# Expert choice in a diffusion layer: scores transposed to one expert per partition, lists built from 128 slot numbers

**Profiler page.** One profiled execution on the slowest core, in us unless ns is written; L12 is line 12 of the kernel. 1 busy time (PEld: TensorE's weight loads), 2 busy tenths in 40 slices (PEclk: granted clock), 3 DMA queues, 4 the chain that ended last, 5 costly groups with the idle time before them and its releaser, 6 DMA issues. The chain is left out here.

```text
span 3234.5 us, 53278 instructions
## 1 busy us (share of the span) xinstructions
PE 2813.3 (87%) x20047; PEld 2495.5 (77%) x20047; DVE 1841.6 (57%) x3831; ACT 1206.3 (37%) x2126; POOL 759.5 (23%) x1203
## 2 busy tenths in 40 slices
PE   6999999878999687869983399999999999999970
PEld 2888788656777576758872399999999999999970
DVE  6666433235555688834546656666666666666635
ACT  3522133213555444323330244444444444444422
POOL 4243000016554446710010001111111111111111
PEclk8999999988999898979985599999999999999995
DMA  7377622438886313143322445555555555555528
GB/s 294 91 244 223 202 89 96 161 89 196 190 197 135 114 42 102 50 139 116 107 112 85 158 157 184 184 183 183 183 183 183 183 183 183 183 183 183 183 54 344
DMA packets 325567, 514.01 MB, mean 159 GB/s; under 512 B 57818, under 2 KB 215650, under 8 KB 323842
## 3 DMA queue, kind: packets, MB, share of 16 engines
q1 hardware_dynamic: 293042, 410.18, 40.1%
q0 software_dynamic: 20256, 67.65, 7.8%
q10 hardware_dynamic: 12096, 33.94, 2.8%
HBM read 404.96 MB, written 122.52 MB: 163 GB/s over the span
## 5 line engine op out<-in xcount | busy, mean ns | idle before, releaser
L2698 DVE TENSOR_TENSOR ex_wlow<-ex_w,ex_whigh 128x2048 fp32r<-128x2048 f32 x192 | 440.1, 2292 | 159.3 <-ACT ex_whigh L2638 159.1
L2638 ACT ACTIVATE ex_whigh<-ex_w 128x2048 fp32r<-128x2048 f32 x192 | 367.0, 1912 | 253.2 <-DMA ex_w<-in_w_up 141.5
L2518 POOL DMA_INDIRECT ff_rows<-ex_YR,ex_sel_out x32 | 82.3, 2572 | 1079.6 <-DVE ex_YC L2690 1074.8
L2526 PE MATMUL ex_Y<-ex_hs_high,ex_whigh 128*128 128x272 f32 x1024 | 302.3, 295 | 17.1 <-DVE ex_hs_low L2714 17.1
L2526 PE MATMUL ex_G<-ex_xs_high,ex_whigh 128*128 128x272 f32 x1024 | 301.1, 294 | 2.3 <-DVE ex_xs_low L2682 2.3
L2528 PE MATMUL ex_G<-ex_xs_high,ex_wlow 128*128 128x272 f32 x1024 | 297.4, 290 | 0.0
L2526 PE MATMUL ex_U<-ex_xs_high,ex_whigh 128*128 128x272 f32 x1024 | 296.9, 290 | 0.0
L2528 PE MATMUL ex_U<-ex_xs_high,ex_wlow 128*128 128x272 f32 x1024 | 296.6, 290 | 0.0
L2528 PE MATMUL ex_Y<-ex_hs_high,ex_wlow 128*128 128x272 f32 x1024 | 296.5, 290 | 0.0
L2527 PE MATMUL ex_G<-ex_xs_low,ex_whigh 128*128 128x272 f32 x1024 | 295.3, 288 | 0.0
L2527 PE MATMUL ex_U<-ex_xs_low,ex_whigh 128*128 128x272 f32 x1024 | 294.9, 288 | 0.0
(11 more groups left out here) (386 smaller groups left out, 7335.8 us busy)
## 6 DMA issues: line engine op xcount, KB each, us to landing
ex_w<-in_w_gate SPq DMA_DIRECT2D x64, 1024.0 KB, 5.3
ex_w<-in_w_up SPq DMA_DIRECT2D x64, 1024.0 KB, 7.7
ex_w<-in_w_down SPq DMA_DIRECT2D x64, 1024.0 KB, 7.0
hg_rows<-hg_pool_rows SPq DMA_DIRECT2D x68, 256.0 KB, 2.9
hp_w<-in_ada_w SPq DMA_DIRECT2D x64, 256.0 KB, 3.7
at_k_high<-key_parts SPq DMA_DIRECT2D x64, 256.0 KB, 4.2
hg_pool_rows<-hp_res ACTq DMA_DIRECT2D x34, 384.0 KB, 2.5
hp_w<-in_w_in SPq DMA_DIRECT2D x48, 256.0 KB, 3.1
```

What stands on the lines that cost most here:

```text
L2518: pool.indirect_dma_start(ff_d, bass.IndirectOffsetOnAxis(ap=sel_out[0:n, i:i + 1], axis=0), src, None, compute_op=ALU.add).then_inc(s_sc, 16)
L2526: nc.tensor.matmul(out, wh, xh, start=start, stop=False)
L2638: nc.scalar.activation(h, v, ACT.Copy).then_inc(s_high, 1)
L2698: nc.vector.tensor_tensor(l, v, h, ALU.subtract).then_inc(s_low, 1)
```

**Old kernel.**

| what | us |
|---|---|
| median of 3 runs | 3240.25 |
| lowest and highest run | 3238.38, 3246.21 |
| the profiled execution, own time | 3236.21 |
| its span in the trace | 3234.5 |
| first and last instruction of the 30 rounds on VectorE (start) | 1691.03, 1750.37 |
| start of the first one-hot compare, start of the last list copy | 1758.52, 1814.21 |
| first issue of a weight load in `experts` | 1817.10 |

**Reference program.**

```python
def _expert_choice_ffn(u, w_router_l, w_gate_l, w_up_l, w_down_l):
    B, N, D = u.shape
    cap = EC_CAPACITY_FACTOR * N // N_EXPERTS
    aff = jax.nn.softmax(jnp.einsum('bnd,de->ben', u, w_router_l).astype(jnp.float32), axis=1)
    gate, idx = lax.top_k(aff, cap)
    xs = jax.vmap(lambda ub, ib: ub[ib])(u, idx)
    hid = jax.nn.silu(jnp.einsum('becd,edf->becf', xs, w_gate_l)) * jnp.einsum('becd,edf->becf', xs, w_up_l)
    out = jnp.einsum('becf,efd->becd', hid, w_down_l) * gate[..., None].astype(u.dtype)
    return jax.vmap(lambda ob, ib: jnp.zeros((N, D), ob.dtype).at[ib.reshape(-1)].add(ob.reshape(-1, D)))(out, idx)
...
def reference(...):
...
        u = rms_norm(x, norm_pre_ffn[l]) * (1 + sc2) + sh2
        ff = _expert_choice_ffn(u, w_router[l], w_gate[l], w_up[l], w_down[l])
        x = x + g2 * rms_norm(ff, norm_post_ffn[l])
```

**Modification.** The scores are transposed by TensorE, so that a partition of `spread` holds one expert (of one of eight tiles, 256 values on a row); the context tile is transposed to 16 partitions. A candidate is then one scalar per partition. In each round VectorE compares the row with that scalar and sums the result in the same instruction (`accum_out`), and TensorE adds the sums of the partitions that hold the same expert, by a product with the 128 x 128 matrix `alike` in fp32r. The bit is set or cleared by two instructions on two columns. After 30 rounds the thresholds are transposed back. For the lists the one-hot matrix has 128 columns and not 256; places from 128 on are lowered by 128, and the payload is written to the first or the second half of `halves` (ten columns), by the place.

```diff
--- before.py
+++ after.py
@@ -2258,22 +2258,26 @@
     BITS = 30
     NP = 5
     with Mem(nc) as m:
-        thr = m.sb("ch_thr", [P, 2 * E_N], I32)
-        cand = m.sb("ch_cand", [P, 2 * E_N], I32)
-        inc = m.sb("ch_inc", [P, 2 * E_N], I32)
-        one, sixteen, before = m.sb("ch_one", [P, P], BF16), m.sb("ch_16", [P, P], BF16), m.sb("ch_before", [P, P], BF16)
+        thr = m.sb("ch_thr", [P, 2 * E_N])
+        cand, cut = m.sb("ch_cand", [P, 2], I32), m.sb("ch_cut", [P, 2], I32)
+        spread, over = m.sb("ch_spread", [P, 3, P]), m.sb("ch_over", [P, 3 * P], BF16)
+        same, alike = m.sb("ch_same", [P, E_N]), m.sb("ch_alike", [P, 2, 8, E_N], F32R)
+        part, wide = m.sb("ch_part", [P, 2, 2], F32R), m.sb("ch_wide", [P, 2, P])
+        one, before = m.sb("ch_one", [P, P], BF16), m.sb("ch_before", [P, P], BF16)
         mask, eq, chosen = (m.sb("ch_" + x, [P, TILES, E_N], BF16) for x in ("mask", "eq", "chosen"))
         need = m.sb("ch_need", [P, 2 * E_N])
         t0, place = m.sb("ch_t0", [P, TILES, E_N]), m.sb("ch_place", [P, TILES, E_N])
-        slot = m.sb("ch_slot", [P, CAP_LAT], BF16)
-        OH = m.sb("ch_OH", [P, 2, TILES, CAP_LAT], BF16)
+        slot = m.sb("ch_slot", [P, P], BF16)
+        OH = m.sb("ch_OH", [P, 2, TILES, P], BF16)
         pay = m.sb("ch_pay", [P, TILES, E_N, NP], BF16)
+        halves = m.sb("ch_halves", [P, TILES, E_N, 2 * NP], BF16)
         lists = m.sb("ch_lists", [P, 3, E_N, NP])
         rowf = m.sb("ch_rowf", [P, 3, E_N])
-        pc, pp = m.ps("ch_pc"), m.ps("ch_pp")
+        pc, pp, pt = m.ps("ch_pc"), m.ps("ch_pp"), m.ps("ch_pt")
         pl = [m.ps(f"ch_pl{i}") for i in range(2)]
         sem = lambda x: m.sem("ch_" + x)
         s_k, s_cst, s_m, s_cnt, s_d, s_pre, s_oh, s_l, s_le = map(sem, ("k", "cst", "m", "cnt", "d", "pre", "oh", "l", "le"))
+        s_sp, s_wide, s_back = map(sem, ("sp", "wide", "back"))
         zero = m.sb("ch_zero", [P, D])
         s_z, s_zo = sem("z"), sem("zo")
         with nc.Block() as block:
@@ -2288,9 +2292,8 @@
             def _(pool):
                 nc.gpsimd.memset(zero[:, :], 0.0).then_inc(s_z, 1)
                 nc.gpsimd.memset(one[:, :], 1.0)
-                nc.gpsimd.memset(sixteen[:, :], float(CAP_LAT // CAP_CTX))
                 nc.gpsimd.memset(before[:, :], 1.0).then_inc(s_k, 1)
-                nc.gpsimd.iota(slot[:, :], [[1, CAP_LAT]], base=0, channel_multiplier=0, allow_small_or_imprecise_dtypes=True)
+                nc.gpsimd.iota(slot[:, :], [[1, P]], base=0, channel_multiplier=0, allow_small_or_imprecise_dtypes=True)
                 nc.gpsimd.iota(pay[:, :, :, 0:1], [[0, ALL]], base=0, channel_multiplier=1, allow_small_or_imprecise_dtypes=True)
                 nc.gpsimd.iota(pay[:, :, :, 1:2], [[1, TILES], [0, E_N]], base=0, channel_multiplier=0,
                                allow_small_or_imprecise_dtypes=True).then_inc(s_k, 1)
@@ -2300,16 +2303,27 @@
 
             @block.tensor
             def _(pe):
+                for i in range(2):
+                    nc.tensor.transpose(pt[:, i * P:(i + 1) * P], g.aff[:, 8 * i:8 * i + 8, :].rearrange("p t e -> p (t e)"), g.ident[:, :])
+                nc.tensor.transpose(pt[0:E_N, 2 * P:3 * P], g.aff[:, CTX_TILE, :], g.ident[:, :]).then_inc(s_sp, 1)
+                for r in range(BITS):
+                    for i in range(2):
+                        pe.wait_ge(s_m, 2 * r + i + 1)
+                        last = nc.tensor.matmul(pc[:, 2 * i:2 * i + 2], alike[:, i].rearrange("p t e -> p (t e)"), part[:, i, :],
+                                                start=True, stop=True, skip_group_check=True)
+                    last.then_inc(s_cnt, 1)
+                pe.wait_ge(s_wide, 1)
+                nc.tensor.transpose(pt[:, 0:P], wide[:, 0, :], g.ident[:, :])
+                nc.tensor.transpose(pt[:, P:P + E_N], wide[0:E_N, 1, :], g.ident[0:E_N, 0:E_N]).then_inc(s_back, 1)
                 pe.wait_ge(s_cst, 1)
-                for r in range(BITS + 1):
-                    pe.wait_ge(s_m, r + 1)
-                    for t in range(LAT_TILES):
-                        nc.tensor.matmul(pc[:, 0:E_N], one[:, :], mask[:, t, :], start=(t == 0), stop=(t == LAT_TILES - 1),
-                                         skip_group_check=True)
-                    nc.tensor.matmul(pc[:, E_N:2 * E_N], sixteen[:, :] if r < BITS else one[:, :], mask[:, CTX_TILE, :], start=True,
-                                     stop=True, skip_group_check=True).then_inc(s_cnt, 1)
+                pe.wait_ge(s_m, 2 * BITS + 1)
+                for t in range(LAT_TILES):
+                    nc.tensor.matmul(pc[:, 0:E_N], one[:, :], mask[:, t, :], start=(t == 0), stop=(t == LAT_TILES - 1),
+                                     skip_group_check=True)
+                nc.tensor.matmul(pc[:, E_N:2 * E_N], one[:, :], mask[:, CTX_TILE, :], start=True,
+                                 stop=True, skip_group_check=True).then_inc(s_cnt, 1)
                 for r, x in enumerate((eq, chosen)):
-                    pe.wait_ge(s_m, BITS + 2 + r)
+                    pe.wait_ge(s_m, 2 * BITS + 2 + r)
                     nc.tensor.matmul(pp[:, 0:ALL], before[:, :], x[:, :, :].rearrange("p t e -> p (t e)"), start=True, stop=False,
                                      skip_group_check=True)
                     for d in range(1, LAT_TILES):
@@ -2321,10 +2335,9 @@
                     if e >= 2:
                         pe.wait_ge(s_le, e - 1)
                     o = OH[:, e % 2]
-                    for h in range(2):
-                        for t in range(LAT_TILES):
-                            nc.tensor.matmul(pl[e % 2][:, h * NP:(h + 1) * NP], o[:, t, h * P:(h + 1) * P], pay[:, t, e, :],
-                                             start=(t == 0), stop=(t == LAT_TILES - 1), skip_group_check=True)
+                    for t in range(LAT_TILES):
+                        nc.tensor.matmul(pl[e % 2][:, 0:2 * NP], o[:, t, :], halves[:, t, e, :],
+                                         start=(t == 0), stop=(t == LAT_TILES - 1), skip_group_check=True)
                     nc.tensor.matmul(pl[e % 2][0:CAP_CTX, 2 * NP:3 * NP], o[:, CTX_TILE, 0:CAP_CTX], pay[:, CTX_TILE, e, :],
                                      start=True, stop=True, skip_group_check=True).then_inc(s_l, 1)
 
@@ -2341,24 +2354,40 @@
                 aff_l, aff_c = g.aff[:, 0:LAT_TILES, :], g.aff[:, CTX_TILE, :]
 
                 def compare(dst, thresholds, op):
-                    f = thresholds[:, :].bitcast(F32)
+                    f = thresholds[:, :]
                     nc.vector.tensor_tensor(dst[:, 0:LAT_TILES, :], aff_l, f[:, 0:E_N].unsqueeze(1).to_broadcast([P, LAT_TILES, E_N]), op)
                     return nc.vector.tensor_tensor(dst[:, CTX_TILE, :], aff_c, f[:, E_N:2 * E_N], op)
 
                 def per_expert(x):
                     return x[:, 0:E_N].unsqueeze(1).to_broadcast([P, LAT_TILES, E_N])
 
-                link(nc.vector.memset(thr[:, :], 0))
+                def count(i):
+                    f, (n, c) = cand[:, :].bitcast(F32), ((P, slice(0, 2 * P)), (E_N, slice(2 * P, 3 * P)))[i]
+                    v = spread[0:n].rearrange("p i t -> p (i t)")[:, c]
+                    nc.vector.tensor_scalar(over[0:n, c], v, f[0:n, i:i + 1], 0.0, ALU.is_ge, ALU.add,
+                                            accum_out=part[0:n, i, 0:1]).then_inc(s_m, 1)
+
+                nc.vector.memset(cand[:, :], 1 << (BITS - 1))
+                nc.vector.memset(part[:, :, :].bitcast(F32), 0.0)
+                link(nc.vector.tensor_reduce(same[:, :], g.ident[:, :].rearrange("p (t e) -> p e t", e=E_N), AX.X, ALU.add))
+                for i, by in enumerate((1.0, float(CAP_LAT // CAP_CTX))):
+                    nc.vector.tensor_scalar(alike[:, i], same[:, :].unsqueeze(1).to_broadcast([P, 8, E_N]), by, None, ALU.mult)
+                dve.wait_ge(s_sp, 1)
+                nc.vector.tensor_copy(spread[:, 0:2, :], pt[:, 0:2 * P].rearrange("p (i t) -> p i t", t=P))
+                link(nc.vector.tensor_copy(spread[0:E_N, 2, :], pt[0:E_N, 2 * P:3 * P]))
                 for r in range(BITS):
-                    bit = 1 << (BITS - 1 - r)
-                    link(nc.vector.tensor_scalar(cand[:, :], thr[:, :], bit, None, ALU.bitwise_or))
-                    if r >= 1:
-                        dve.wait_ge(s_cnt, r)
-                    compare(mask, cand, ALU.is_ge).then_inc(s_m, 1)
+                    bit, following = 1 << (BITS - 1 - r), (1 << (BITS - 1 - r)) >> 1
+                    count(0)
+                    count(1)
                     dve.wait_ge(s_cnt, r + 1)
 
-                    link(nc.vector.tensor_scalar(inc[:, :], pc[:, 0:2 * E_N], CAP_LAT - 0.5, float(bit), ALU.is_ge, ALU.mult))
-                    link(nc.vector.tensor_tensor(thr[:, :], thr[:, :], inc[:, :], ALU.bitwise_or))
+                    link(nc.vector.tensor_scalar(cut[:, :], pc[:, 0:4:2], CAP_LAT - 0.5, float(bit), ALU.is_lt, ALU.mult))
```

(12 more changed lines are left out.)

**Outcome.** The edit saved 0.56% of the run time.

The kernel with the change takes 3222.2 us (median of 6 runs, 3219.58 to 3226.92), the kernel before 3239.32 us beside it (3232.41 to 3246.21). The ratio is 0.9944, with a 95% interval from 0.9930 to 0.9957: 17 us faster by the medians, 14 to 23 us by the interval.

The account below looks back on a forecast made before the run. The prediction took the serial chain VectorE, TensorE, VectorE to bound the stage, and VectorE the lists. Rounds saving 10 us and lists 4.5, say 15 us, gave 3225 us, range 3214 to 3235.

Parts of the forecast that it names:

- the stage stands alone: Threshold and list stage: nothing runs beside its VectorE, TensorE, VectorE chain, so nearly every microsecond saved shows in the end.
- A round at 1.56 us for 1.89: Each threshold round, with one small update fewer and two products for 17, falls to about 1.56 us; 30 rounds save 10 us.
- The doubling: In the rounds, a summing compare lasting twice the plain one: 0.4 us more, rounds 3 us slower in all; slower kernel 0.03.
- the dropped update: In each threshold round, one small VectorE update is removed, saving 0.22 us.
- turning the scores and turning the thresholds back: Before and after the rounds: costs about 3 us, taken as equal to the first round's saved wait for GpSimd's constants.
- The lists, 8.5 us gained and 4 us paid: List making: half the columns save 8 us in 256 one-hot compares and 0.5 us behind; new work costs 4 us.
- The two halves at 1.7 us each: Writing the payload halves for the lists: 1360 elements each, 1.7 us each, by 1282 ns for 1024 elements.
- the slow strided write: Payload halves at 916 ns per 272 elements, 4.6 us each; with doubled compares about 5 us lost; slower kernel 0.03.

**Why the prediction was right, and where it was off.**

The main cause of the faster time is a shorter chain of small instructions on VectorE in a stage that no work of the next one overlaps. From the last score to the first weight load of the experts it is 113.58 us instead of 127.45, 13.87 us less, and the time behind that point is the same within 0.4 us. Of it, the 30 rounds that find the thresholds, with their start and end, give 8.71 us, measured with the new rounds and the old lists, and the lists with 128 slot numbers give 5.16 us, measured with the new lists and the old rounds; the sum is 13.87. In the rounds most of the gain isn't owed to the turned scores: with the bit updated by two instructions instead of three, on scores that lie as before, the stretch falls by 6.24 us, and with the scores turned but the update in three steps only by 1.18 us (by estimate some 2.7 us, had not its first candidate taken 1.66 us instead of 0.17 beside GpSimd's work).

- **That the stage stands alone, and what is saved in it shows at the end.** Right. It was forecast from the wait of the next stage for its lists; from the first weight load to the end it takes 1417.4 us before and 1417.7 us after.
- **A round at 1.56 us for 1.89, 10 us in all.** It takes 1.60 us; 29 rounds save 8.6 us. The terms were 0.45 us for two updates, 0.64 for two summing compares and 0.5 from there to the counts, which makes 1.59 and not the 1.56 us of the forecast. That the sum of 1.59 lies so near is luck, as two terms missed in opposite directions. The updates take 0.39 us, as each works on 2 columns instead of 32 (160 ns for 192). The compares take 0.74 us, before 0.50: the larger part of that is the context tile, whose compare runs over 128 columns instead of 16 and lasts 329 ns for 168; the row of 256 lasts 479 ns, against 425 ns for the plain compare of before. The doubling that would have made the rounds slower did not come: 0.74 us is half as much again. The sum is fetched by an instruction of its own, 83 and 71 ns, which runs almost wholly beside the compares (the second ends 0.01 us after its compare). The Trainium skill, in "VectorE: DVE Perf Modes", section "Two Vector instructions with no wait between them", says that an operation that also writes its accumulator is two instructions; the trace agrees, with a read of the accumulator behind each of the 60 compares.
- **That the dropped update is the larger part of a round's gain (0.22 of 0.33 us).** Right: dropped alone, it takes a round from 1.89 to 1.68 us. In the turned rounds the third update costs about as much: with it a round takes 1.80 us, without it 1.60. What the turning adds on top is 0.08 us a round, and by the timelines most of that is the two updates, which take 0.39 us on 2 columns and 0.46 on 32; the quicker counting behind the compares (0.47 us for 0.72) is nearly eaten by the longer compares. No run took these three apart.
- **That turning the scores and turning the thresholds back (3 us) is paid for by not waiting for GpSimd's constants.** Right within 0.3 us: the first use of a count comes 1.55 us sooner, the way from the last count to the ties takes 1.29 us more. The 3 us were not measured by themselves; only the balance was.
- **The lists, 8.5 us gained and 4 us paid.** Measured 9.0 us and 3.84 us. The reasoning was that a compare hangs on its width only in part, 55 ns between 16 and 256 columns, so half the columns save 0.03 us: it is 32 ns (269 to 237). The Trainium skill, in "VectorE: DVE Perf Modes", section "The perf-mode tier table (the rule you actually need)", gives such a scalar operation on bf16 four elements a cycle; by the 0.96 GHz of the same page that is an estimate of 33 ns for 128 columns less, and the trace agrees.
- **The two halves at 1.7 us each, sized from a long operation of the same kind, with the slow strided write as the way to a slower kernel.** They take 1.62 us. The 916 ns per 272 elements of another operation that writes single bf16 values at a stride didn't carry over to runs of five.
- **The time, 3225 us.** Measured 3222.2. The stretch was forecast 14.5 to 15 us shorter and is 13.9; it comes so near because the rounds gave 1.3 us less than forecast and the lists 0.7 us more. The medians lie 17 us apart, 3 us more than the stretch explains; its 13.9 us lie at the lower edge of the interval of the whole time (14 to 23 us). No part of the trace has these 3 us; runs of the kernel before spread from 3230 to 3248 us, so it is left open whether they are more than chance.

**What to carry to other kernels.**

In a serial loop between two engines, count the dependent instructions before changing the layout: here dropping one of three updates of 0.2 us gave 6.2 us in 30 rounds, while turning the data, with 2 products in place of 17, gave 1.2 us by itself and 2.5 us on top of it. The narrow operations of this stage barely follow their width (with half the columns, a one-hot compare of 269 ns lost 12% of its time), so an operation saved is worth more than a smaller one, and a one-time preparation of 3.8 us pays only because 256 operations follow it. When a change has two parts, run each alone: here the stretch that holds both told within some 0.2 us whether they add, where the whole time of one kernel spread by 18 us (3230 to 3248 us in 29 runs).

**What the runs showed of the hardware that was not expected.**

- Two fp32r products with 2 columns, each with its load of 128 x 128, keep TensorE as busy as 17 bf16 products of 16 columns: 18.16 us in 29 rounds, against 18.04. One load takes 287 ns for fp32r and 105 for bf16, at the same granted clock of 0.50.
- A tiny integer operation on VectorE (128 x 2 elements) took 1.66 us while GpSimd ran two operations, and 0.17 us otherwise; a like one of before (128 x 32) took 0.79 us for 0.18, and ended as GpSimd's long fill of 0.95 us did (1691.82 and 1691.79 us). Timeline lines of the kernel before:

```profile
1690.84 0.95 POOL L2289 MEMSET ch_zero<- 128x1024 f32 x1 [10.22 <-POOLq L54]
1690.91 0.09 DVE L2351 MEMSET ch_thr<- 128x32 int32 x1 [1.03 <-PEq L54]
1691.03 0.79 DVE L2354 TENSOR_SCALAR ch_cand<-ch_thr 128x32 int32<-128x32 int32 x1
```

Not every VectorE operation beside GpSimd was longer. With the bit updated by two instructions and all else as before, the first compare of 256 columns started under the same fill and took 0.42 us, as the later ones did:

```profile
1692.16 0.95 POOL L2289 MEMSET ch_zero<- 128x1024 f32 x1 [10.22 <-POOLq L54]
1692.24 0.09 DVE L2351 MEMSET ch_cand<- 128x32 int32 x1 [1.03 <-PEq L54]
1692.36 0.42 DVE L2345 TENSOR_TENSOR ch_mask<-affinities,ch_cand 128x256 bf16<-128x256 f32 x1
```

The Trainium skill, in "SBUF — State Buffer", section "SBUF: two separate sides", says that VectorE and GpSimd share a pair of ports: a GpSimd operation and a VectorE operation in one of the faster modes that use two ports exclude each other, whichever starts first keeps the pair for its whole instruction, and a VectorE operation that reads two inputs from SBUF is kept out only by a GpSimd operation that reads SBUF. The row of 0.79 us and the compare of 0.42 us agree with that, as the fill started first and reads nothing; the 1.66 us lasted over two GpSimd operations and not one. No run here shows the mode of these operations, and none moved GpSimd's work away, so the cause is argued and not shown.
